# A two-block transformer kernel: preparing weights' halves at other places among small operations, the decays' powers a layer earlier, the memory's rows turned between token tiles

### Which function is being tuned?

```python
def first_block(...):                      # x is 256 tokens x 1024
    for l in range(2):
        mix = _mixer(h, w_in[l], ..., w_pa[l], w_pb[l], w_o[l])   # merged @ w_o
        x = _layer_norm(DN_ALPHA * x + g1 * mix, ln1_g[l], ln1_b[l])
        ffn = _moe(h, w_router, router_bias, w_gate[l], w_up[l], w_down[l])
        x = _layer_norm(DN_ALPHA * x + g2 * ffn, ln2_g[l], ln2_b[l])

def _mixer(...):
    merged = g_a * (out_a @ w_pa) + g_b * (out_b @ w_pb)
    return merged @ w_o

def hybrid_layer(x, mem, ...):
    ret = bidirectional_retention(rq_h, rk_h, rv, jax.nn.log_sigmoid(ret_decay_fwd),
                                  jax.nn.log_sigmoid(ret_decay_bwd))
    mk, mv = jnp.split(rms_norm(mem, norm_mem_g) @ w_mem_kv, 2, axis=-1)
    # x += merged branches @ w_out; then x += (silu(h @ w_g) * (h @ w_u)) @ w_down
```

### What was edited?

Three things change; no operation is added or taken away.

1. Weights' halves past small work. In the last expert (n = 19) ScalarE and VectorE do the activation of expert 19 and the rounded halves of expert 18 ahead of the two weights' halves. At the first block's output projection ScalarE makes the high half of `out` 3 ahead of the merge's last quarter. In the second block VectorE makes the low half of `out` 2 after the merge's third quarter and no longer ahead of the branch, and ScalarE makes the high half that follows `out` 3 ahead of the norm of token tile 1 (VectorE's order there stays).
2. VectorE's and ScalarE's `decays` (log-sigmoid of 16 numbers by Exp and Ln) go from expert 8 of layer 1 to layer 0's attention, after the last softmax.
3. In the second block's feed-forward, TensorE turns the memory's rows for layer 1 between the two token tiles of the last four `down` units, instead of ahead of them.

```diff
--- before.py
+++ after.py
@@ -686,11 +686,13 @@
 
                 acc = []
 
-                def down(*ii):
+                def down(*ii, between=lambda: None):
                     if not acc:
                         acc.extend(bank(pe, "acc", kind, l, t, c) for t in range(2) for c in range(2))
                     us = [unit(kind, l, "d", i) for i in ii]
                     for t in range(2):
+                        if t:
+                            between()
                         for i, u in zip(ii, us):
                             if t == 0:
                                 pe.wait_ge(*lo_made(u[0]))
@@ -738,11 +740,9 @@
                     leave(key, ("gated", kind, l, i))
                     if i == 2:
                         acts_turned(1)
-                    if i == n - 1:
-                        tail()
                     if i < n - 2:
                         down(i - 2)
-                down(n - 4, n - 3, n - 2, n - 1)
+                down(n - 4, n - 3, n - 2, n - 1, between=tail)
                 for t in range(2):
                     for c in range(2):
                         leave(("acc", kind, l, t, c), ("res", kind, l, "ff", t, c))
@@ -1534,8 +1534,12 @@
                         act.activation(y_halves(q)[0][:, v], src, ACT.Copy).then_inc(*up("y_hi", l, q, c))
 
                 for n in range(NT):
+                    if n == NT - 1:
+                        silu(n)
+                        act_hi(n - 1)
                     taken("A", l, "gu", n, 0)
-                    silu(n)
+                    if n < NT - 1:
+                        silu(n)
                     taken("A", l, "gu", n, 1)
                     if n == 0:
                         mod_turn(l, "rt")
@@ -1544,7 +1548,7 @@
                         leave_bank(one_hot_T, ("oT", l), "oT", l, src=lambda b: b[:, :].rearrange("p (b t) -> p b t", b=2))
                     if n in (4, 8):
                         rows_of_slot(1 + n // 4)
-                    if n >= 1:
+                    if 1 <= n < NT - 1:
                         act_hi(n - 1)
                     if n >= 2:
                         taken("A", l, "d", n - 2)
@@ -1552,11 +1556,6 @@
                         for c in range(2):
                             leave_bank(Y[0][:, 512 * c:512 * c + 512], ("d", l, 3, c), "y_first", l, c, src=lambda b: b[:, :],
                                        of=("acc", l, 0, c))
-                    if l and n == 8:
-                        act.wait_ge(*at("dec_a"))
-                        act.activation(R[:, 32:48], R[:, 16:32], ACT.Exp).then_inc(*up("dec_exp"))
-                        act.wait_ge(*at("dec_w"))
-                        act.activation(R[:, 96:112], R[:, 48:64], ACT.Ln).then_inc(*up("dec_ln"))
                     if l and n == 12:
                         mem_norm(0)
                     if n == 16:
@@ -1671,6 +1670,11 @@
                 values_hi(3)
                 powers(4)
                 powers(5)
+                if l == 0:
+                    act.wait_ge(*at("dec_a"))
+                    act.activation(R[:, 32:48], R[:, 16:32], ACT.Exp).then_inc(*up("dec_exp"))
+                    act.wait_ge(*at("dec_w"))
+                    act.activation(R[:, 96:112], R[:, 48:64], ACT.Ln).then_inc(*up("dec_ln"))
                 gate(4)
                 turned(4, 0)
                 next_gate(4)
@@ -1699,10 +1703,12 @@
                     v = G[:, 1024 * j:1024 * (j + 1)]
                     act.activation(v, v, ACT.Sigmoid).then_inc(*up("sg", l, j))
                 for m in range(4):
+                    if m == 3:
+                        taken("A", l, "pa", 1)
                     act.wait_ge(*at("p_merged", "A", l, m))
                     act.activation(H[0][:, 2 * m:2 * m + 2, :], G3[:, 2 * m:2 * m + 2, :], ACT.Copy).then_inc(*up("mg_hi", "A", l, m))
-                    if m % 2:
-                        taken("A", l, "pa", m // 2)
+                    if m == 1:
+                        taken("A", l, "pa", 0)
                 bcast(l, 2, G[:, 0:1024])
                 mod_turn(l, "out")
                 for i in range(3):
@@ -1858,8 +1864,8 @@
                 lift(sid, g, None, 0)
                 taken("B", l, "out", 1)
                 taken("B", l, "out", 2)
+                taken("B", l, "out", 3)
                 rms((*sid, 1), x[:, 1, :], xn[:, 1, :], xn[:, 1, :], small(3, 1), "res", "B", l, "out", 1, 1)
-                taken("B", l, "out", 3)
                 lift(sid, g, None, 1)
                 ffn("B", l, 11, lambda i: mem_norm(1) if l == 0 and i == 6 else None, lambda: mem_lift(1) if l == 0 else None)
 
@@ -2222,17 +2228,19 @@
                                           ).then_inc(*up("y_lo", l, q, c))
 
                 for n in range(NT):
+                    if n == NT - 1:
+                        gated(n)
+                        act_lo(n - 1)
                     taken("A", l, "gu", n, 0)
-                    gated(n)
+                    if n < NT - 1:
+                        gated(n)
                     taken("A", l, "gu", n, 1)
-                    if n >= 1:
+                    if 1 <= n < NT - 1:
                         act_lo(n - 1)
                     if n == 2:
                         mod_turn(l, "moe")
                     if n >= 2:
                         taken("A", l, "d", n - 2)
-                    if l and n == 8:
-                        decays()
                     if n in (9, 13, 17):
                         sum_up((n - 5) // 4)
                     if n == 18:
@@ -2373,6 +2381,8 @@
                 values_lo(3)
                 divided(4)
                 divided(5)
+                if l == 0:
+                    decays()
                 next_gate(3)
                 gate(4)
                 turned(4, 0)
@@ -2511,6 +2521,9 @@
                 dve.tensor_tensor(B[1][:, 0:2, :], ps("T", "ret", l)[:, :].rearrange("p (b s) -> p b s", b=2),
                                   B[0][:, 0:2, :].bitcast(F32), ALU.subtract).then_inc(*up("ret_lo", l))
 
+                def next_gate(n, i):
+                    taken("B", l, "gate", n, i)
+
                 def branch(z):
                     n, slot = BRANCH_ORDER[z], z % 2
                     for m in range(4):
@@ -2531,6 +2544,8 @@
                             dve.wait_ge(*at("br_hi", l, m))
                             dve.tensor_tensor(H[1][:, 2 * m:2 * m + 2, :], tv.rearrange("p (k s) -> p k s", k=2),
                                               H[0][:, 2 * m:2 * m + 2, :].bitcast(F32), ALU.subtract).then_inc(*up("br_lo", l, m))
+                            if m == 2:
+                                next_gate(3, 3)
                     taken("B", l, "br", n)
 
                 def scored(p):
@@ -2559,9 +2574,6 @@
                     dve.wait_ge(*at("B_hi", "B", l, p))
                     dve.tensor_tensor(B[1][:, d, :], ps("pv2", "B", l, p)[:, 0:S], B[0][:, d, :].bitcast(F32), ALU.subtract
                                       ).then_inc(*up("B_lo", "B", l, p))
-
-                def next_gate(n, i):
-                    taken("B", l, "gate", n, i)
 
                 scored(0)
                 divided(0)
@@ -2588,8 +2600,8 @@
                     next_gate(2, i)
                 branch(1)
                 branch(2)
-                for i in range(4):
-                    taken("B", l, "gate", 3, i)
+                for i in range(3):
+                    next_gate(3, i)
                 branch(3)
 
                 def add(which, t, y):
```

### Where does the old version spend its time?

One profiled execution on the slowest core, in us unless ns is written; L12 is line 12 of the kernel. 1 busy time (PEld: TensorE's weight loads), 2 busy tenths in 40 slices (PEclk: granted clock), 3 DMA queues, 4 the chain that ended last, 5 costly groups with the idle time before them and its releaser, 6 DMA issues.

```text
span 1860.1 us, 27533 instructions
## 1 busy us (share of the span) xinstructions
PE 1727.4 (93%) x11564; PEld 1520.7 (82%) x11564; DVE 1170.4 (63%) x1288; ACT 942.1 (51%) x1059; POOL 220.6 (12%) x233
## 2 busy tenths in 40 slices
PE   4998997999799899799979999999999999989999
PEld 2886885888588688687769889889989999979998
DVE  2546558899763656988887475455445656555443
ACT  4334435877443454677755354354445545444442
POOL 0420010000033001000004401100001620100000
PEclk9999998999899899899999999999999999999999
DMA  9874566999658335499856345356655544545552
GB/s 364 297 266 145 184 243 233 359 381 361 226 192 276 112 103 194 171 376 369 317 181 215 116 135 171 124 189 207 213 184 170 169 127 135 181 136 181 181 185 87
DMA packets 207305, 393.28 MB, mean 211 GB/s; under 512 B 6128, under 2 KB 143344, under 8 KB 191312
## 3 DMA queue, kind: packets, MB, share of 16 engines
q1 hardware_dynamic: 204768, 381.71, 59.4%
q0 software_dynamic: 1712, 7.50, 1.1%
q10 hardware_dynamic: 704, 2.33, 0.3%
HBM read 390.46 MB, written 1.05 MB: 210 GB/s over the span
## 4 chain that ended last, share of the span: by engine, by line
PE 70%; DVE 11%; ACT 6%; issue 6%; POOL 4%; DMA 1%; SPq 1%; POOLq 0%; ACTq 0%; DVEq 0%
PE ps L546 21%; PE ps L547 20%; PE ps L548 20%; DVE low L1894 4%; ACT whi L1326 3%; PE ps L644 2%; POOL TB L2768 1%; DVE small L1956 1%; DMA raw<-in_w_in 1%; PE ps L847 1%; SPq L438 1%; PE ps L830 1%; PE ps L663 1%; PE ps L815 1%; DVE T L2313 1%
## 5 line engine op out<-in xcount | busy, mean ns | idle before, releaser
L1894 DVE TENSOR_TENSOR low<-raw,whi 128x2048 fp32r<-128x2048 f32 x310 | 713.7, 2310 | 430.9 <-ACT whi L1326 430.1
L1326 ACT ACTIVATE whi<-raw 128x2048 fp32r<-128x2048 f32 x310 | 591.6, 1912 | 344.0 <-PE ps L548 317.1
L546 PE MATMUL ps<-Hh,whi 128*128 128x256 f32 x1536 | 440.7, 287 | 14.9 <-DVE Bl L2334 14.9
L547 PE MATMUL ps<-Hl,whi 128*128 128x256 f32 x1536 | 436.1, 284 | 0.0
L548 PE MATMUL ps<-Hh,low 128*128 128x256 f32 x1536 | 436.0, 284 | 0.0
L546 PE MATMUL ps<-whi,Hh 128*128 128x256 f32 (+1 forms) x896 | 299.4, 334 | 39.2 <-DVE low L1894 15.5
L546 PEld LDWEIGHTS ps<-Hh,whi 128*128 128x128 f32 x1536 | 296.1, 193 | 32.5 <-issue 16.1
L547 PEld LDWEIGHTS ps<-Hl,whi 128*128 128x128 f32 x1536 | 296.2, 193 | 0.5
L548 PEld LDWEIGHTS ps<-Hh,low 128*128 128x128 f32 x1536 | 296.1, 193 | 0.0
L547 PE MATMUL ps<-low,Hh 128*128 128x256 f32 (+1 forms) x896 | 294.3, 328 | 0.0
L548 PE MATMUL ps<-whi,Hl 128*128 128x256 f32 (+1 forms) x896 | 293.5, 328 | 0.0
(11 more groups left out here) (326 smaller groups left out, 2159.2 us busy)
## 6 DMA issues: line engine op xcount, KB each, us to landing
raw<-in_w_gu SPq DMA_DIRECT2D x80, 1024.0 KB, 5.5
raw<-in_w_ff SPq DMA_DIRECT2D x66, 1024.0 KB, 5.1
raw<-in_w_in SPq DMA_DIRECT2D x58, 1024.0 KB, 5.8
raw<-in_w_d SPq DMA_DIRECT2D x40, 1024.0 KB, 5.8
raw<-in_w_gate SPq DMA_DIRECT2D x32, 1024.0 KB, 5.5
ada<-in_w_ada SPq DMA_DIRECT2D x18, 1024.0 KB, 7.2
G<-in_w_ada SPq DMA_DIRECT2D x16, 1024.0 KB, 8.4
raw<-in_w_out SPq DMA_DIRECT2D x16, 1024.0 KB, 5.0
```

The source lines that it names most:

```text
L546: pe.matmul(out, lhs[0], rhs[0], start=start, stop=False)
L547: pe.matmul(out, lhs[0], rhs[1], start=False, stop=False)
L1326: act.activation(wide(i, whi), wide(i, raw), ACT.Copy).then_inc(*up("w_hi", i))
L1894: dve.tensor_tensor(wide(i, low), wide(i, raw), wide(i, whi).bitcast(F32), ALU.subtract).then_inc(*up("w_lo", i))
```

### How long did it take before?

| | |
|---|---|
| median of 3 runs | 1864.56 us (1860.59 to 1864.92) |
| profiled execution, its own time | 1861.93 us |
| span of its profile | 1860.1 us |
| TensorE matmul busy | 1727.4 us, 93% |
| TensorE weight load busy | 1520.7 us, 82% |
| VectorE busy | 1170.4 us, 63% |
| ScalarE busy | 942.1 us, 51% |
| GpSimd busy | 220.6 us, 12% |
| mean granted TensorE clock | 0.965 |
| read from HBM | 390.46 MB, 210 GB/s over the span |

### What happened to the run time?

New time over old: 0.9855, so faster.

The changed kernel took 1837.38 us (median of 4 runs, 1833.96 to 1837.47) where the kernel before took 1863.3 us (median of 4, 1860.59 to 1864.92). The ratio is 0.9855 with a 95% interval of 0.984 to 0.987: 24 to 30 us faster. The forecast was 1850 us, between 1842 and 1858.

The account below looks back on a forecast made before the run. TensorE was taken as busy 93% of the span, leaving only a share of its small waits to gain. Terms of 6.6, 4, 3, 2 and 2 us sum to 17.6, cut to 15: 1850 us, between 1842 and 1858.

Parts of the forecast that it names:

- Last expert: Last expert: small halves stop queuing behind 2.3 us subtractions; 3 of 3.6 us stay in layer 0, 0 in layer 1.
- Feed-forward's first tiles: Second block, once per layer: low half starts about 5 us sooner, TensorE loses a 3.3 us wait twice; 6.6 us.
- Decays: Powers leave an expert stage with forced table loads: 3 us off, about 1 back in layer 0's attention; 2 net.
- Output projections: Last low half about 1 us sooner in all four; 4 us, less any wait for the third low half.
- a loss that the forecast had named as possible: Second-block projections: third low half opens a 3 us wait each; with bare decays, time 1869 us; slower given 0.02.
- Memory's rows turned between the token tiles: Removes a 1.8 us buffer wait and a similar one for ScalarE, but crowds VectorE in the second tile; 2 us.
- The cut from 17.6 to 15: Whole kernel: terms sum to 17.6 us, 15 expected, since gaps regrow further on.

### Why the forecast fell short: the half clock behind the waits was left out

The kernel became 1.45% faster (0.9855, interval 0.984 to 0.987; medians 1863.3 and 1837.4 us). The forecast was 1850 us. Its direction and its list of places were right; the time lies outside its range, because each place was priced by the length of TensorE's wait alone, and then the sum was cut.

**The main cause.** TensorE stopped waiting for small operations and weights' halves that stood behind longer work on ScalarE and VectorE: its idle time fell from 132.7 to 116.9 us, by 15.8. The forecast had added up 17.6 us of such waits and then cut the sum to 15. The other part of the gain is that the same 11564 matmuls took 8.8 us less, 1718.6 us against 1727.4. In the kernel before, TensorE came out of such waits at a mean granted clock of 0.58 to 0.66 (a mix of 2.4 GHz and 1.2 GHz) in the next 5 to 7 us; in the changed kernel the same work runs at 1.00. Matmul by matmul, the slow work behind the four waits named here had cost 2.8, 1.5, 1.6 and 1.5 us, 7.4 together. That this is close to 8.8 is in part luck: stretches at half clock differ between executions, and with the decays' powers alone moved, all four stretches stayed and TensorE was still busy only 1720.3 us in its profile. The Trainium skill, on the page TensorE: Matmul & The Clock Gate (What's actually happening), says that the throttled state is the default and that "activity releases the throttle"; the trace agrees, with half clock behind waits of 3.61 us and, twice, of 2.97 us, and behind a pair of 1.67 and 1.78 us. It does not come behind every such wait: the wait of 3.25 us that the change opens in the second block's merge had half clock behind it in the changed kernel, and the same wait of 3.26 us had none where VectorE's low half inside the merge was moved alone.

That the clock is a cost of the idleness and not of the place was tested: with nothing moved and 24 spare matmuls put into each of two waits of 3.2 us, the waits stayed as long, the half clock behind both was gone, and the work behind them took 1.49 and 1.50 us less. Five profiles with these waits unfilled all have the half clock at both places. A wait of 3.2 us there cost 4.7. The time of the whole kernel, with a ratio of 0.9991 (0.9981 to 1.0001), agrees with these 3 us and also with nothing.

Step by step; five parts were also run alone, each on the kernel before:

| part | forecast, us | run alone, ratio (interval) | us |
|---|---|---|---|
| last expert: small halves first | 3 | 0.9960 (0.9948 to 0.9971) | 7.5 |
| decays' powers into layer 0 | 2 | 0.9975 (0.9963 to 0.9987) | 4.7 |
| fourth feed-forward unit's high half ahead of the norm | 6.6 | 0.9947 (0.9931 to 0.9964) | 9.9 |
| third output unit's low half inside the merge | part of 4 | 0.9991 (0.9976 to 1.0007) | 1.7 |
| memory's rows between the token tiles | 2 | 0.9985 (0.9975 to 0.9996) | 2.8 |

The five sum to 26.6 us, and the whole change gave 27 by its ratio. That is no proof that the parts leave each other alone: the five intervals together leave about 5.6 us open to either side (an estimate from their half-widths), and the first block's projections are not in the sum. The first block's output projections were not run alone; in the trace of the changed kernel their last wait is 0.6 us shorter in layer 0 and 1.2 us shorter in layer 1, about as forecast.

- **Last expert, forecast 3 us: mis-sized, 7.5.** The step took 0.6 us off the layer 0 wait of 3.6 us without a reason, and left out the clock: at expert 18's down product 3.8 us of gap went and 2.8 us of slow matmuls behind it, of which 0.4 came back. For layer 1 it forecast that the gain would return at the memory's banks, and nothing was left of it there: of the 2.1 us that went, 1.0 came back at those banks and 1.0 at half clock behind them.
- **Feed-forward's first tiles, forecast 6.6 us for a wait of 3.3 us that goes in each layer: mechanism right, size off, 9.9 timed and 7.9 in the trace.** The 3.25 us gap fell to 0.03 in both layers. Missing were the 1.5 us of half clock behind each; 0.8 us each came back, since the norm of the second token tile is now slower (below). The 2 us between the trace and the timed median are not explained; the interval (6.7 to 12.9 us) holds both.
- **Decays, forecast 3 us off in an expert of layer 1 and 1 back in layer 0's attention: mis-sized, 4.7.** Three gaps of TensorE in layer 1's experts became shorter by 4.0 us together. The 1 us charged in layer 0 was a misreading: TensorE's 7.4 us wait for VectorE in attention lies at 163 to 171 us, and the decays went to 200 us, where TensorE waits for VectorE not at all; with the decays there it waited 0.2 us between 190 and 250 us, as it had before.
- **Output projections, forecast 1 us each, 4 in all: right, about 3.7 over the four by the traces.** In the second block a gap of 3.65 us at the third unit took the place of two earlier waits, a loss that the forecast had named as possible; the projection still ends 1.0 and 0.9 us sooner.
- **Memory's rows turned between the token tiles, forecast 2 us: the two waits of 1.67 and 1.78 us went as forecast**, 3.5 us from matmul to matmul, and in the trace the half clock behind them as well. That half clock is missing in one profile with both waits in place, so it is not paid in each execution; the timed gain, 0.7 to 4.7 us, does not tell how much of it counts.
- **The cut from 17.6 to 15 "since gaps regrow" was wrong.** Gaps did regrow outside its terms, by 0.8 us at each of the two feed-forwards, but the slow matmuls that went with the waits, 7.4 us at the four places, outweigh that.

**One wait need not be the change's.** The profile of the changed kernel has a new wait of 1.6 us for a modulation weight's DMA near 242 us, with a stretch at half clock behind it. The kernel with the decays moved alone does not have it, and the kernel with nothing moved but the spare matmuls, which come a thousand microseconds later, has one of 1.2 us at the same tile. So it can come without the change; the two profiles that have it do not show how often it comes in either kernel. With the clock behind it, it may be part of why the profiles differ by 24.6 us and the ratio gives 27.

### What carries over to other kernels?

Price a wait of the matrix engine by its length and by the clock of what comes behind it: look up the granted clock of what follows, and count the slow matmuls at their own duration against the same matmul elsewhere. Look in several profiles, since a stretch at half clock can be missing in the next one. In a program-ordered queue, a 0.4 us operation that the matrix engine needs next goes ahead of a 2.3 us one that it needs later, and a long copy whose data are ready goes ahead of a chain that waits for others. Before charging a moved operation with a wait seen in "the same stage", check the time of that wait against the time of the new place.

### What did the runs show of the hardware beyond that?

- A small operation of GpSimd waits out a subtraction of VectorE. The norm's 128x1 multiply-add, in the kernel before and then in the changed kernel, where VectorE's subtraction runs from 1212.14 to 1214.43 us:

```profile
1224.95 0.19 POOL L2635 TENSOR_SCALAR small<-small 128x1 f32<-128x1 f32 x1 [16.34 <-ACT T L1351]
```

```profile
1213.49 0.98 POOL L2647 TENSOR_SCALAR small<-small 128x1 f32<-128x1 f32 x1 [16.34 <-ACT T L1351]
```

  It grew from 0.19 to 0.98 us and ended with the subtraction; it did the same in layer 1 (0.98 us at 1648.74 us). That is the 0.8 us that came back at each feed-forward. The Trainium skill, SBUF — State Buffer (SBUF: two separate sides), says that VectorE with two SBUF inputs and GpSimd take a shared pair of ports as an exclusive lock; both rows agree with that.
- A switch of ScalarE's table took 1.28 us here and the activation behind it began 1.29 us after the load did (848.90 to 850.19 us), with the operation ahead of the load ended 0.02 us before it. The Trainium skill, ScalarE: Activation LUTs (What ACT_TABLE_LOAD costs), gives about 1.28 us for the load and 1.38 us more for a drain; the load agrees, the drain does not show at this place, and the measurement decides.
- The stretches at half clock move from execution to execution where nothing near them was changed: one stood at 1191 us in the kernel before, and none in the kernels with only the decays or only the memory's rows moved. A single profile of such a kernel is therefore good to a few microseconds at best, and a place is better judged by its own matmuls than by the span.
